# Exponents of the compressed attention branch: one instruction for four heads, or one per head

### What is the reference?

```python
def block(qb):                       # 8 query tiles
    ...
    s = jnp.einsum('bqhgd,bihd->bhgqi', qblk, kc)          # 63 compressed keys
    valid = cmp_end[None, :] <= t[:, None]
    p_cmp = jax.nn.softmax(jnp.where(valid, s, -1e30), axis=-1) * valid
    o_cmp = jnp.einsum('bhgqi,bihd->bqhgd', p_cmp, vc)
    ...                              # selected and window branches, also softmax
    o = g[..., 0:1] * o_cmp + g[..., 1:2] * o_slc + g[..., 2:3] * o_win
```

### Which lines change?

A compressed step's exponent becomes four instructions, one per head, each with that head's minimum as bias and its sum accumulated into `exp_sum`. GpSimd's subtraction, VectorE's reduction and the two semaphores between are gone. In the scheduler's table the exponent is given as 1420 ns instead of 410, VectorE's part as 173 instead of 620, and the subtraction is struck out; the order of all the instructions is therefore laid anew.

```diff
--- before.py
+++ after.py
@@ -357,9 +357,7 @@
     s_clow = sem("cmp_scores_low_copied")
     s_cmk = sem("cmp_scores_low_masked")
     s_csum = sem("cmp_scores_masked")
-    s_csub = sem("cmp_max_taken")
     s_cexp = sem("cmp_probs")
-    s_cadd = sem("cmp_probs_summed")
     s_norm = sem("probs_scaled")
     s_normc = sem("compressed_probs_scaled")
     s_pt = sem("probs_turned")
@@ -683,8 +681,8 @@
                 ops["cscore", s] = "P", 610, s
                 after["cscore", s] = after_scores(s, 0) + [("stack_lo", stacks_needed(step) - 1)]
                 for kind, eng, dur, *deps in (("clow", "A", 440, ("cscore", s), reuse), ("cmask", "G", 610, ("clow", s), ("masks_in", 0)),
-                                              ("csum", "V", 650, ("cmask", s)), ("csub", "G", 610, ("csum", s)),
-                                              ("cexp", "A", 410, ("csub", s)), ("gate", "V", 620, ("cexp", s)),
+                                              ("csum", "V", 650, ("cmask", s)),
+                                              ("cexp", "A", 1420, ("csum", s)), ("gate", "V", 173, ("cexp", s)),
                                               ("gates", "G", 205, ("gate", s)), ("cscale", "G", 610, ("gates", s))):
                     ops[kind, s] = eng, dur, s
                     after[kind, s] = deps + [("gate_mul", 3)] * (s == 3 * EARLY)
@@ -750,7 +748,7 @@
             after["wo_lo", n] = [("wo_hi", n)]
             ops["wo_mm", n] = "P", 2880, 60
             after["wo_mm", n] = [("wo_lo", n), ("values", last), ("z_lo", 7)]
-        kinds = ["z_turn", "z_hi", "z_lo", "wo_load", "wo_hi", "wo_lo", "wo_mm", "gla_rms", "gla_gate", "values", "half", "output", "gated", "low", "high", "turn", "gate", "gates", "cmax", "cexp", "csub", "cmask", "clow", "cscale", "scale",
+        kinds = ["z_turn", "z_hi", "z_lo", "wo_load", "wo_hi", "wo_lo", "wo_mm", "gla_rms", "gla_gate", "values", "half", "output", "gated", "low", "high", "turn", "gate", "gates", "cmax", "cexp", "cmask", "clow", "cscale", "scale",
                  "exponent", "csum", "mask_max", "cscore", "score", "gate_z", "gate_mul", "first_mul", "gate_sig", "stack_lo", "stack_hi", "stack_turn",
                  "gate_lo", "gate_hi", "gate_mm", "gate_end",
                  "load", "load_in", "masks", "masks_in", "even_keys", "even_in", "odd_keys", "odd_in", "wo_in"]
@@ -1732,9 +1730,12 @@
             act.activation(probs(s)[:, :, 0:NCMP], low, ACT.Copy).then_inc(s_clow, 1)
 
         def compressed_exponent(s):
-            act.wait_ge(s_csub, compressed_count(s))
-            x = probs(s)[:, :, 0:NCMP]
-            act.activation(x, x, ACT.Exp, scale=-1.0).then_inc(s_cexp, 1)
+            act.wait_ge(s_csum, compressed_count(s))
+            for g in range(GRP):
+                n = GRP * s + g
+                x = probs(s)[:, g, 0:NCMP]
+                ins = act.activation(x, x, ACT.Exp, bias=NM[:, n:n + 1], scale=-1.0, accum_out=SU[:, n:n + 1])
+            ins.then_inc(s_cexp, 1)
 
         def tile_hi(u):
             s, i = units[u]
@@ -1922,12 +1923,6 @@
             pool.wait_ge(s_sig, 8 + 4 * half + b + 1)
             pool.tensor_tensor(NZ[:, b, cols], NZ[:, b, cols], SG[:, b], ALU.mult).then_inc(s_zm, 1)
 
-        def compressed_less_max(s):
-            x = probs(s)[:, :, 0:NCMP]
-            pool.wait_ge(s_csum, compressed_count(s))
-            pool.tensor_tensor(x, x, NM[:, GRP * s:GRP * s + GRP].unsqueeze(2).to_broadcast([P, GRP, NCMP]),
-                               ALU.subtract).then_inc(s_csub, 1)
-
         def gates(s):
             kv, qt, br = steps[s]
             n = slice(GRP * s, GRP * s + GRP)
@@ -1970,8 +1965,6 @@
                 gate_gla(n)
             elif kind == "cmask":
                 compressed_mask(n)
-            elif kind == "csub":
-                compressed_less_max(n)
             elif kind == "gated":
                 gated_output(n)
             elif kind == "gates":
@@ -2369,8 +2362,6 @@
             n = slice(GRP * s, GRP * s + GRP)
             if br == 0:
                 dve.wait_ge(s_cexp, compressed_count(s))
-                dve.tensor_reduce(SU[:, n], probs(s)[:, :, 0:NCMP], FREE, ALU.add).then_inc(s_cadd, 1)
-                dve.wait_ge(s_cadd, compressed_count(s))
             else:
                 dve.wait_ge(s_exp, masked_count(s, GRP - 1))
             dve.reciprocal(RG[:, n], SU[:, n]).then_inc(s_rcp, 1)
```

### What did one profiled run look like?

One profiled execution on the slowest core, in us unless ns is written; L12 is line 12 of the kernel. 1 busy time (PEld: TensorE's weight loads), 2 busy tenths in 40 slices (PEclk: granted clock), 3 DMA queues, 4 the chain that ended last, 5 costly groups with the idle time before them and its releaser, 6 DMA issues.

```text
span 804.0 us, 12539 instructions
## 1 busy us (share of the span) xinstructions
PE 784.5 (98%) x4570; PEld 666.0 (83%) x4570; DVE 497.7 (62%) x981; ACT 421.8 (52%) x893; POOL 428.4 (53%) x434
## 2 busy tenths in 40 slices
PE   7999999999999999999899999999999999999995
PEld 7878888888888888788788888889878888888883
DVE  3783459971761505447999999999950273525526
ACT  4601154213342204768999889999952624435433
POOL 3303126426132121667898989899945373653653
PEclk9999999999999999999999999999999999999998
DMA  9511111211112120361400000000077232332247
GB/s 311 120 53 42 40 50 27 66 27 43 38 40 52 28 53 27 88 158 27 105 2 2 1 1 2 1 2 2 2 256 254 78 105 79 96 101 79 92 133 221
DMA packets 39920, 58.38 MB, mean 73 GB/s; under 512 B 11281, under 2 KB 17713, under 8 KB 39858
## 3 DMA queue, kind: packets, MB, share of 16 engines
q1 hardware_dynamic: 39570, 56.52, 23.7%
q0 software_dynamic: 288, 1.05, 0.8%
HBM read 49.16 MB, written 5.25 MB: 68 GB/s over the span
## 4 chain that ended last, share of the span: by engine, by line
PE 85%; DVE 7%; ACT 3%; issue 1%; DMA 1%; POOL 1%; SPq 0%; DVEq 0%; ACTq 0%; POOLq 0%
PE psum L1075 45%; PE psum L1372 7%; PE psum L1395 4%; PE psum L1352 4%; PE psum L1396 4%; PE psum L1353 4%; PE psum L1191 3%; DVE gla_att L2232 2%; DVE gla_b L2223 1%; DMA w_raw<-in_w_out 1%; PE psum L1242 1%; PE psum L997 1%; PE psum L996 1%; PE psum L995 1%; PE psum L1101 1%
## 5 line engine op out<-in xcount | busy, mean ns | idle before, releaser
L1873 POOL TENSOR_TENSOR w_lo<-w_raw,w_hi 128x512 fp32r<-128x512 f32 x124 | 177.6, 1436 | 300.1 <-ACT w_hi L1518 299.6
L1518 ACT ACTIVATE w_hi<-w_raw 128x512 fp32r<-128x512 f32 x124 | 78.2, 634 | 301.3 <-PE psum L1075 285.0
L1075 PE MATMUL psum<-w_hi,xT_hi 128*128 128x512 f32 x256 | 100.5, 393 | 0.0
L1075 PE MATMUL psum<-w_hi,xT_lo 128*128 128x512 f32 x256 | 99.7, 389 | 0.0
L1075 PE MATMUL psum<-w_lo,xT_hi 128*128 128x512 f32 x256 | 99.6, 389 | 0.0
L2384 DVE TENSOR_TENSOR pT_lo<-psum,pT_hi 128x512 fp32r<-128x512 f32 (+1 forms) x148 | 94.5, 655 | 3.5 <-ACT pT_hi L1749 2.5
L1749 ACT ACTIVATE pT_hi<-psum 128x512 fp32r<-128x512 f32 (+1 forms) x148 | 82.6, 571 | 13.2 <-PE psum L1372 8.0
L1947 POOL TENSOR_TENSOR p_slc<-p_slc,gate_over_sum 128x512 f32<-128x512 f32 x79 | 80.3, 1041 | 1.0
L1352 PE MATMUL psum<-kT,qT_hi_lo 128*128 128x384 f32 (+3 forms) x192 | 66.0, 348 | 0.1
L1353 PE MATMUL psum<-kT,qT_hi_lo 128*128 128x384 f32 (+3 forms) x192 | 60.3, 328 | 0.0
L1395 PE MATMUL psum<-pT_hi,v_hi_lo 128*128 128x512 f32 x132 | 59.1, 447 | 0.0
(11 more groups left out here) (297 smaller groups left out, 1896.9 us busy)
## 6 DMA issues: line engine op xcount, KB each, us to landing
w_raw<-in_w_in SPq DMA_DIRECT2D x56, 256.0 KB, 2.7
w_raw<-in_ple_gate SPq DMA_DIRECT2D x32, 256.0 KB, 2.5
w_raw<-in_w_out SPq DMA_DIRECT2D x30, 256.0 KB, 2.7
x_tok<-in_x SPq DMA_DIRECT2D x8, 512.0 KB, 6.7
h_tok<-in_x SPq DMA_DIRECT2D x8, 512.0 KB, 6.2
kT<-kT SPq DMA_DIRECT2D x12, 256.0 KB, 4.1
out<-h_tok SPq DMA_DIRECT2D x6, 512.0 KB, 5.5
w_raw<-in_ple_proj SPq DMA_DIRECT2D x8, 256.0 KB, 2.5
```

Of the source, the lines that this page charges most:

```text
L1075: mm = pe.matmul(out, lhs, rhs, start=(first and n == 0), stop=(final and n == 2))
L1518: act.activation(w_hi(i)[:, 0:w], w_in(i)[:, 0:w], ACT.Copy).then_inc(s_whi, 1)
L1873: pool.tensor_tensor(w_lo(i)[:, 0:w], w_in(i)[:, 0:w], w_hi(i)[:, 0:w].bitcast(F32), ALU.subtract).then_inc(s_wlo, 1)
```

### How fast was the old version?

| | |
|---|---|
| median of 3 runs | 805.02 us (804.47 to 805.67) |
| the profiled execution's own time | 805.81 us |
| its span | 804.0 us |
| busy share of TensorE / VectorE / ScalarE / GpSimd over the span | 98% / 62% / 52% / 53% |
| attention steps, roughly | 360 to 580 us of the span |
| granted TensorE clock | 0.997 |

### What did the forecast say?

Between 400 and 580 us all engines are almost full and ScalarE becomes the fullest, delaying TensorE. 805.0 plus about 4, with a little given back by the shorter chain and VectorE's relief, gives 809; predicted 808.8 us, between 804.0 and 815.0.

### Faster or slower?

New time over old: 1.0031, so close to no change.

The changed kernel takes 807.59 us (median of 7 runs, 806.86 to 808.14), the kernel before 805.02 us beside it: a ratio of 1.0031, 95% interval 1.0022 to 1.0041, so 2.5 us slower. The profiled execution has a span of 806.1 us against 804.0.

A forecast was written before the change was run, and what follows sets the result against it.

The forecast's parts named there:

- Four exponents of 63 columns: ScalarE, compressed steps: about 0.33 us each, 1.3 us for four, 0.9 us more than now; sixteen times that is 14.5 us.
- fills ScalarE to about 179 of 180 us: Attention, 400 to 580 us: some 12 us added make ScalarE fullest, delaying TensorE's turned tiles; about 4 us more needed.
- In the opening: 380 to 400 us: ScalarE already works 19.19 of 20 us; an extra 1 to 2 us go straight to the end.
- The other side: Rival: VectorE at 97% is the limit, ScalarE's additions hide in idle time, 802 us; over 0.2% faster had chance 0.20.
- its relief: VectorE, compressed steps: 16 sums of 406 ns taken away, 6.5 us; in the rival this passes to the end.
- reordered list: Rival's newly laid instruction order: hides ScalarE's additions in its 13.5 us of idle time.

The follow-up runs named there:

- the relief alone: Kernel before, its order kept, with GpSimd's subtraction and VectorE's sum left out and one 252-column exponent per compressed step: 803.00 us, ratio 0.9976.

### Why was the prediction right in its number and wrong in its reason?

The forecast was 808.8 us, slower with chance 0.66; measured were 807.59 us and 2.5 us slower. That the number came so near was luck, since the way to it fails. The main cause of the measured 2.5 us is the new order of instructions that the scheduler's random search drew for the changed durations, and not ScalarE's added work at run time: with one exponent in place of four and the new order kept, the kernel took 807.91 us, and in other draws of the same search the changed kernel took 806.16 and 807.12 us, the kernel before 806.02 and 807.04. By the means of three draws each, about 1.6 of the 2.5 us are the draw: the kernel before has the best of its three, the changed one the worst of its three.

- *Four exponents of 63 columns take 0.33 us each of ScalarE's stream, 0.9 us more per compressed step, 14.5 us in all.* Right, nearly to the size: 1.33 us from the start of the first of the four to the next work, and ScalarE's busy time over the span is 435.2 us against 422.1 us with one exponent in the same order, 13.1 us. The Trainium skill, page "ScalarE: Activation LUTs", section "What ACT_TABLE_LOAD costs", gives an activation 280 ns and 0.833 ns per column where the bias is a pointer operand, 186 ns in place of 280 where it is an immediate. For 63 columns these are estimates of 332 and 238 ns, and this case's traces agree: 341 ns with the bias, 245 ns without it.
- *That fills ScalarE to about 179 of 180 us; it becomes the fullest engine, holds up TensorE, and costs about 4 us.* This is the step that failed. ScalarE did become the fullest of the three engines that feed TensorE, but at 174.98 of 180 us between 400 and 580 us: the added work there was 10.9 us, and the new order with one exponent has 164.08 us of ScalarE there, less than the 166.45 of the kernel before. And in the order that it ran in, it held up nothing: with one exponent in place of four and the new order kept, TensorE was busy for 178.64 us in place of 178.62, and the two kernels ran in step from 395 to 590 us. Most of the 10.9 us went into waits of ScalarE for TensorE's turned tiles, which were 12.0 us with one exponent and 2.7 us with four. Busy shares were read as if the instructions stood in the old order. In that order the step is true, and too mild: with subtraction and sum left out, four exponents took 814.09 us and one 803.00, 11.1 us. There ScalarE's waits for turned tiles were 6.7 us with one exponent and 4.6 with four, and VectorE's waits for ScalarE's copies of turned tiles rose from 4.6 to 11.4 us.
- *In the opening, 1 to 2 us more go straight to the end.* The size was right and the reason not. Counted from a product ahead of the attention, TensorE was 1.34 us later than in the kernel before at the sixth product of a turned tile with the values; with one exponent per step and the same order it was 1.68 us later at the same place. The opening's loss belongs to the order: a copy of queries ahead of tile copies leaves TensorE without work for 2.73 us, and the granted clock is at 0.50 for 3.4 us behind that. With the query copies on ScalarE and VectorE put behind those tile copies the clock stayed at 1.00 and the trace has TensorE level with the kernel before there, while the measured time, 807.27 us, is not clear of noise from that of the change.
- *The other side: VectorE is the real limit, its relief passes to the end, 802 us.* With the relief alone, in the old order, the kernel took 803.00 us, 2.1 us less. That much was there to be had, and the newly laid order took it away: the same instructions in it took 807.91 us, 4.9 us more.
- What the prediction passed over is that a changed duration in the scheduler's table draws the whole order anew. Over three starts of the search that moved the kernel before by up to 0.19% (1.5 us) and the changed one over 0.23% (1.9 us), against a forecast of 3.8 us and a measured difference of 2.5. It named the "reordered list" only as a help on the faster side.

Open: whether longer exponents make orders worse by a part of the 0.9 us by which the means of three draws differ; how much of the loss the half clock in the opening makes, which the traces put at about 1.2 us and the times do not resolve; and which of TensorE's many small waits after 400 us make up the rest of its delay, since none of them alone is long.

### What carries over to other kernels?

When a program lays its order by a search, a change of one duration is two changes. Keep the old order and change the work, keep the new order and take the work away, and time a few other draws of both kernels, before a difference of some tenths of a per cent is put down to the work. The kernel to compare with is a draw too: here two other draws of the kernel before were 0.06% (not clear of noise) and 0.19% slower than the one in use. An engine's busy share tells what an added instruction costs only as long as the order stands: here the same 13 us on ScalarE cost 11 us in one order and nothing in another.

### What did the runs show of the hardware?

- A bias operand lengthens a 63-column exponent by 96 ns (341 against 245 ns, both with an accumulated sum), while the read of the accumulator, 194 ns by itself, costs only 0.09 us of the stream: it starts 0.24 us after its exponent, and the next exponent 0.09 us after it.
- After a hole of 2.73 us in the opening of the attention TensorE's granted clock fell to 0.50, the lower of its two levels, 1.2 GHz. The changed kernel, every other microsecond (stretch, its length, busy us of TensorE, weight loads, VectorE, ScalarE and GpSimd with their instructions, granted clock, DMA share, GB/s):

```profile
388.00:389.00 1.00, 0.00 (x0) 0.00 (x0) 0.97 (x2) 1.00 (x4) 0.00 (x0) 1.00 0.31 68
390.00:391.00 1.00, 1.00 (x7) 0.87 (x6) 0.92 (x3) 0.98 (x4) 0.00 (x0) 0.81 0.90 197
392.00:393.00 1.00, 1.00 (x6) 0.91 (x5) 1.00 (x5) 0.94 (x3) 0.56 (x2) 0.50 0.76 289
394.00:395.00 1.00, 1.00 (x8) 0.87 (x8) 0.24 (x1) 0.38 (x2) 1.00 (x2) 0.99 0.00 0
```

  With the query copies put behind the tile copies that TensorE waited for, its waits there were 0.71, 2.00 and 0.76 us long and the clock stayed at 1.00 throughout. From the same product ahead of the attention to the sixth product of a turned tile with the values, TensorE ran the same instructions in both kernels and idled for 2.73 and 2.71 us; it took 48.87 us with the stretch at half the clock and 47.47 without, so that stretch of 3.4 us cost 1.40 us in these two traces. It does not sort the orders: two other draws with such a stretch (a mean granted clock of 0.91 between 380 and 400 us) took 806.16 and 806.02 us, two without one 807.12 and 807.04.
